# Second tile mixed up to v's norm ahead of the first FFN, later mixers in two halves

### What does this kernel compute?

```python
mod = silu(c) @ w_ada + b_ada                  # shift1, scale1, gate1, shift2, scale2, gate2
h = rms_norm(x, norm1_pre) * (1 + scale1) + shift1
z = h @ w_in                                   # 1536 columns: u 512, v 512, pooling 512
u, v = gelu(z[:, :512]), layer_norm(gelu(z[:, 512:1024]))
y_a = u * (causal 128x128 mix of v per head + b_spatial)
y_b = (trailing means of 2, 4, 8, 16 rows minus the row) @ w_pool, scaled
x = x + gate1 * rms_norm(concat(y_a, y_b) @ w_out, norm1_post)
h = rms_norm(x, norm2_pre) * (1 + scale2) + shift2
f = square(relu(h @ w_fc1)) @ w_fc2            # 1024 -> 4096 -> 1024
out = x + gate2 * rms_norm(f, norm2_post)
```

### What does the change do?

Tile 1's mixer up to v's norm (stages 1 to 7) runs ahead of the first FFN, woven into tile 0's mixer and ahead of `dve_late(1)`; its rest and the mixer of tile 2 run in the first FFN. From then on a mixer has two halves: stages 1 to 7 in steps 9 to 13 two tiles ahead, stage 8 to 11 in steps 1, 3 and 4 one tile ahead, 13 to 15 as before. Stage 6 is split into 6 (u), 7 (v and its norm) and 9 (pooling). The third late chunk is staged in `fc2buf` and not in `xb`, so the first slabs wait for VectorE's sums over it, and `w_fc1`'s second piece stands behind them in GpSimd's queue. More slabs are written back later (`WB`).

```diff
+WB = (3, 2, 4, 1, 3, 2, 4, 3, 3, 2, 4, 1, 3, 2, 4, 4)
+AHEAD2 = {9: (1,), 10: (3,), 11: (4,), 12: (5,), 13: (6, 9, 7)}
+AHEAD1 = {1: (8,), 3: (10,), 4: (11,)}
+NORM2 = {12: 13, 14: 14, 15: 15}
+FIRST = {1: ((1, 8),), 3: ((1, 10), (1, 11)), 6: ((2, 1),), 7: ((2, 3),), 8: ((2, 4),), 9: ((2, 5), (1, 13)),
+         10: ((2, 6), (2, 9), (2, 7), (1, 14)), 11: ((1, 15),), 12: ((2, 8),), 13: ((2, 10), (2, 11))}
+def stages(i, jp, nt):
+    if i == 0:
+        return FIRST.get(jp, ())
+    out = ()
+    if 3 <= i + 1 < nt:
+        out += tuple((i + 1, m) for m in AHEAD1.get(jp, ()))
+    if i + 2 < nt:
+        out += tuple((i + 2, m) for m in AHEAD2.get(jp, ()))
+    if i + 1 < nt and jp in NORM2:
+        out += ((i + 1, NORM2[jp]),)
+    return out
...
-        PAIR_HOME = ((4, 5, 6, 7), (0, 1, 2, 3), (8, 2, 3, 2))
+        PAIR_HOME = ((4, 5, 6, 7), (0, 1, 2, 3), (8, 9, 2, 3))
...
         def wb_tile(q):
-            return 1 + (q + q // 4) % 4
+            return WB[q]
...
@@ pool_slab
-            if G == 2:
-                e.wait_ge(S["p_ada"], NB)
+            if G < 4:
+                e.wait_ge(S["d_unit"], 19 if G < 2 else 21)
@@ gpsimd_program
-            e.wait_ge(S["p_ada"], NB - 1)
-            for G in range(2):
-                pool_slab(e, G)
             pool_mix(e, 0, 8)
             pool_fc1(e, 0)
+            pool_slab(e, 0)
+            pool_slab(e, 1)
             pool_fc1(e, 1)
-            pool_slab(e, 2)
-            pool_slab(e, 3)
-            pool_fc1(e, 2)
...
+                    elif n == 1:
+                        pool_slab(e, 2)
+                        pool_slab(e, 3)
+                        pool_fc1(e, 2)
-                    if n == 3:
+                    if n == 5:
                         pool_fc1(e, 3)
@@ tensor_program
             pe_mix(e, 0, 10)
             pe_mix(e, 0, 11)
+            pe_mix(e, 1, 4)
             pe_late(e, 0)
+            pe_mix(e, 1, 5)
+            pe_mix(e, 1, 6)
+            pe_mix(e, 1, 7)
             pe_mix(e, 0, 15)
             pe_late(e, 1)
...
-                    if n == 3:
+                    if n == 4:
                         pe_late(e, 2)
-                    if i + 1 < NT:
-                        pe_mix(e, i + 1, jp)
+                    for t, m in stages(i, jp, NT):
+                        pe_mix(e, t, m)
@@ vector_program
-            dve_late(e, 0, range(8))
             e.wait_ge(S["d_gp"], 4)
             dve_mix(e, step, 0, 10)
             dve_mix(e, step, 0, 11)
-            dve_late(e, 1, range(4))
+            dve_mix(e, step, 1, 1)
+            dve_mix(e, step, 1, 3)
+            dve_late(e, 0, range(8))
+            dve_mix(e, step, 1, 4)
+            dve_mix(e, step, 1, 5)
+            dve_mix(e, step, 1, 9)
+            dve_mix(e, step, 1, 7)
             dve_mix(e, step, 0, 13)
             dve_mix(e, step, 0, 14)
-            dve_late(e, 1, range(4, 8))
+            dve_late(e, 1, range(8))
             dve_modulation(e, 1)
             e.wait_ge(S["d_mc"], 4)
             dve_mix(e, step, 0, 15)
+            dve_late(e, 2, range(1))
+            dve_gate2_bias(e)
+            dve_late(e, 2, range(1, 4))
...
                     if i == 0 and jp == 1:
-                        dve_late(e, 2, range(8))
+                        dve_late(e, 2, range(4, 8))
```

More of the change, by code:

```diff
@@ L30, with begun_by, mixed_by @@
 FB = (4, 5)
+def stages(i, jp, nt):
[9 more added lines that the diff above has]
+    return out
+def begun_by(i, nt):
+    return min(i + 3, nt)
+def mixed_by(i, nt):
+    return 3 if i == 0 else min(i + 2, nt)
 class Count:
@@ L134, in stg4, with xs, hx @@
             return tmp[:, ti, :] if ti < 2 else vg[:, ti - 2, :]
-        def xs(slot, s):
-            return xb[:, slot, s * 1024:(s + 1) * 1024]
+        def xs(i, s):
+            return xb[:, i % 3, s * 1024:(s + 1) * 1024]
+        def hx(t):
+            return t if t < 2 else (t - 1) % 2
         top = [0]
@@ L162, in build @@
         scb = rl[:].rearrange("p a c -> p (a c)").rearrange("p (k m) -> p k m", k=8)
[L164 to L168, removed]
+        bada_row = tmp[0:1, :, :].rearrange("p a c -> p (a c)")
+        bada_row2 = gp2[0:1, :]
         mrow = pt[0:1, :, 0:256]
         def home8(slot):
-            if slot == 8:
-                return xb[:, 2, :]
+            if slot >= 8:
+                return fc2buf[:, 2 * slot - 16:2 * slot - 14, :, :].rearrange("p a j n -> p (a j n)").bitcast(F32)
             return fc1_flat[:, slot * 4096:(slot + 1) * 4096].bitcast(F32)
@@ L202, in fc1_home, with n2_banks @@
         def fc1_home(c):
-            return (c + 2) % 4
+            return (2, 3, 0, 1)[c]
+        def n2_banks(i):
+            return (2, 3) if i == 0 else MB
         def rows2(dram, i):
@@ L312, in sync_program @@
                         sp_store(e, i - 1, jp - 3)
-                    if jp == 6 and i + 2 < NT:
+                    if jp == 5 and i > 0 and i + 2 < NT:
                         sp_x_load(e, i + 2)
@@ L318, in sync_program @@
                 sp_store(e, NT - 1, s)
-            for sl in range(min(3, NT)):
+            for sl in range(3):
                 e.wait_ge(S["st_x%d" % sl], 32 * len(range(sl, NT, 3)))
@@ L382, in gpsimd_program, with pe_transposes, pe_norm1, pe_norm2 @@
                         pool_slab(e, n + 2)
-                    if n == 3:
+                    elif n == 1:
[3 more added lines that the diff above has]
+                    if n == 5:
                         pool_fc1(e, 3)
-                    if i + 1 < NT:
-                        pool_mix(e, i + 1, jp)
+                    for t, m in stages(i, jp, NT):
+                        pool_mix(e, t, m)
                 pool_slab(e, 16 * i + 18)
                 pool_slab(e, 16 * i + 19)
-        def pe_transposes(e, n, act_h, dve_h, act_t, dve_t, i):
+        def pe_transposes(e, pair, act_h, dve_h, done, i):
             for s in range(2):
                 e.wait_ge(S[act_h] if s == 0 else S[dve_h], i + 1)
[L395 to L399, removed]
                 for k in range(8):
-                    ins = e.transpose(out=bank_bf(MB[s])[:, k * 128:(k + 1) * 128],
+                    ins = e.transpose(out=bank_bf(pair[s])[:, k * 128:(k + 1) * 128],
                                       in_=hbf[:, s, k * 128:(k + 1) * 128], identity=ident[:])
-                ins.then_inc(S["p_tr"], 1)
+                ins.then_inc(S[done], 1)
+        def pe_norm1(e, t):
+            if t == 2:
+                e.wait_ge(S["d_gp"], 6)
+            elif t > 0:
+                e.wait_ge(S["d_gm"], 4 * t)
+            pe_transposes(e, MB, "a_h1", "d_h1", "p_t1", t)
+        def pe_norm2(e, i):
+            if i == 0:
+                e.wait_ge(S["d_gp"], 4)
+            elif i == 1:
+                e.wait_ge(S["a_vg"], 6)
+            else:
+                e.wait_ge(S["a_vg"], 2 * begun_by(i - 1, NT))
+                e.wait_ge(S["d_gm"], 4 * mixed_by(i - 1, NT))
+            pe_transposes(e, n2_banks(i), "a_h2", "d_h2", "p_t2", i)
         def pe_mix(e, i, m):
-            hT = hP[:, i % 2]
+            hT = hP[:, hx(i)]
             if m == 4:
-                pe_transposes(e, 1, "a_h1", "d_h1", "a_t1", "d_t1", i)
+                pe_norm1(e, i)
             elif m == 5:
@@ L428, in pe_mix @@
                     ins.then_inc(S["p_u"], 1)
+            elif m == 7:
                 for s in range(2):
@@ L435, in pe_mix @@
             elif m == 8:
+                if i > 1:
+                    e.wait_ge(S["a_t2"], i)
+                    e.wait_ge(S["d_t2"], i)
                 for s in range(2):
@@ L519, in pe_late @@
             else:
-                e.wait_ge(S["l_ba1"], 16)
+                e.wait_ge(S["d_gm"], 8)
                 for hf in range(2):
-                    cols = slice(hf * 512, (hf + 1) * 512)
-                    e.matmul(ps[:, MB[hf], :], lhsT=ones[:, :], rhs=acc[:, cols], start=True, stop=False)
-                    ins = e.matmul(ps[:, MB[hf], :], lhsT=ones[0:1, :], rhs=bada_row(1)[:, cols], start=False, stop=True)
+                    ins = e.matmul(ps[:, MB[hf], :], lhsT=ones[:, :], rhs=acc[:, hf * 512:(hf + 1) * 512],
+                                   start=True, stop=True)
             ins.then_inc(S["p_red"], 1)
@@ L563, in tensor_program @@
             pe_mix(e, 0, 6)
-            for n in range(9, 11):
-                pe_ada(e, n)
+            pe_mix(e, 0, 7)
+            pe_ada(e, 9)
+            pe_ada(e, 10)
             e.wait_ge(S["a_wsp"], 1)
@@ L597, in tensor_program, with hbf_free @@
                         pe_fc2(e, i, jp - 2)
-                    if n == 3:
+                    if n == 4:
                         pe_late(e, 2)
-                    if n == 4:
-                        e.wait_ge(S["d_gp"], 6)
-                    if i + 1 < NT:
-                        pe_mix(e, i + 1, jp)
+                    for t, m in stages(i, jp, NT):
+                        pe_mix(e, t, m)
                 pe_fc2(e, i, 14)
```

(159 more changed lines are left out.)

45 lines of the change are left out of this document (20 added, 25 removed).

### What does the profiler show before the change?

One profiled execution on the slowest core, in us unless ns is written; L12 is line 12 of the kernel. 1 busy time (PEld: TensorE's weight loads), 2 busy tenths in 40 slices (PEclk: granted clock), 3 DMA queues, 4 the chain that ended last, 5 costly groups with the idle time before them and its releaser, 6 DMA issues.

```text
span 1383.8 us, 26778 instructions; the slowest of 8 cores (1374.2 to 1383.8 us)
## 1 busy us (share of the span) xinstructions
PE 1289.6 (93%) x8738; PEld 859.2 (62%) x8882; DVE 715.0 (52%) x1909; ACT 514.3 (37%) x1123; POOL 357.9 (26%) x360
## 2 busy tenths in 40 slices
PE   5893479999999999999999999999999999999996
PEld 1462246666767676766667676767676766767674
DVE  1357323646546564646474655556465646455421
ACT  0111212535344343425253534434352535353321
POOL 1010113443333323222222222232222222222231
PEclk9885668999999999999999999999999999999998
DMA  9999985899979686644445453535354443544353
GB/s 224 292 282 236 203 168 77 142 174 150 190 153 197 129 196 147 189 123 142 148 122 165 126 153 122 168 108 164 118 173 126 140 153 120 157 135 121 118 176 105
DMA packets 89755, 219.03 MB, mean 158 GB/s; under 512 B 5906, under 2 KB 6162, under 8 KB 85780
## 3 DMA queue, kind: packets, MB, share of 16 engines
q1 hardware_dynamic: 72180, 174.16, 41.2%
q0 software_dynamic: 17440, 43.16, 21.5%
HBM read 235.29 MB, written 25.17 MB: 188 GB/s over the span
## 4 chain that ended last, share of the span: by engine, by line
PE 90%; DMA 4%; DVE 3%; issue 2%; ACT 0%; SPq 0%; DVEq 0%; POOL 0%; ACTq 0%; POOLq 0%
PE ps L593 32%; PE ps L472 31%; PE ps L452 8%; PE ps L426 4%; PE ps L416 4%; PE ps L432 4%; DMA fc_sb<-wada 2%; PE ps L401 2%; PE ps L494 1%; DMA fc_sb<-wadb 1%; PE ps L488 1%; DVE fc_sb L905 1%; DMA fc2buf<-w_fc 1%; PE ps L440 1%; DVE xb L905 1%
## 5 line engine op out<-in xcount | busy, mean ns | idle before, releaser
L593 PE MATMUL ps<-hP,fc_sb 128*128 128x256 bf16 x4096 | 489.9, 275 | 4.2 <-ACT hP L618 4.2
L379 POOL TENSOR_TENSOR hid<-rl 128x512 bf16<-128x512 f32 x256 | 273.6, 1069 | 794.2 <-ACT rl L708 788.7
L472 PE MATMUL ps<-fc2buf,hid 128*128 128x512 bf16 x1936 | 468.3, 381 | 7.2 <-POOL hid L379 0.8
L593 PEld LDWEIGHTS ps<-hP,fc_sb 128*128 128x128 bf16 x4096 | 402.3, 99 | 92.3 <-issue 7.0
L472 PEld LDWEIGHTS ps<-fc2buf,hid 128*128 128x128 bf16 x2048 | 200.5, 98 | 194.0 <-issue 9.3
L708 ACT ACTIVATE rl<-ps 128x512 f32<-128x512 f32 x256 | 153.5, 600 | 389.3 <-PE ps L593 386.5
L452 PE MATMUL ps<-w_out_sb,yT 128*128 128x512 bf16 x496 | 118.3, 388 | 8.4 <-DVE tmp L860 7.4
L618 ACT ACTIVATE hP<-ps,mc 128x128 bf16<-128x128 bf16 x256 | 92.9, 467 | 60.8 <-PE ps L401 51.2
L452 PEld LDWEIGHTS ps<-w_out_sb,yT 128*128 128x128 bf16 x512 | 50.7, 99 | 70.9 <-issue 14.3
L673 ACT ACTIVATE junk<-ps 128x512 bf16<-128x512 f32 x64 | 38.2, 597 | 145.4 <-PE ps L452 145.4
L757 DVE TENSOR_SCALAR hP<-ps,mc 128x128 bf16<-128x128 bf16 x256 | 67.5, 336 | 44.1 <-PE ps L401 43.0
(11 more groups left out here) (95 smaller groups left out, 1007.5 us busy)
## 6 DMA issues: line engine op xcount, KB each, us to landing
fc2buf<-fc2s SPq DMA_DIRECT2D x200, 512.0 KB, 4.4
fc2buf<-w_fc POOLq DMA_DIRECT2D x56, 512.0 KB, 8.0
xb<-x SPq DMA_DIRECT2D x16, 1024.0 KB, 8.0
out<-xb SPq DMA_DIRECT2D x32, 512.0 KB, 6.5
fc_sb<-wada SPq DMA_DIRECT2D x12, 1024.0 KB, 38.0
fc_sb<-wadb SPq DMA_DIRECT2D x11, 1024.0 KB, 21.9
fc_sb<-w_fc POOLq DMA_DIRECT2D x4, 2048.0 KB, 24.7
fc2s<-fc2buf SPq DMA_DIRECT2D x16, 512.0 KB, 7.5
```

Source lines behind the costliest of these rows:

```text
L379: e.tensor_tensor(out=hid[:, jp % 3, :], in0=rl[:, jp % 2, :], in1=rl[:, jp % 2, :], op=ALU.mult).then_inc(S["g_hid"], 1)
L472: ins = e.matmul(ps[:, 2 * s + hf, :], lhsT=hid[:, jp % 3, jj * T + s * 128:jj * T + (s + 1) * 128], rhs=fc2buf[:, sl, jj, hf * 512:(hf + ...
L593: ins = e.matmul(ps[:, FB[jp % 2], jj * T:(jj + 1) * T], lhsT=fc1_sb[:, fc1_home(jp // 4), k, (j % 8) * 128:(j % 8 + 1) * 128], rhs=h2T[:, ...
```

### How fast was the old version?

| what | before |
|---|---|
| median of 3 runs | 1423.93 us |
| profiled execution, its own time | 1385.53 us |
| its span (slowest core) | 1383.8 us |
| TensorE busy | 1289.6 us, 93% |
| VectorE / ScalarE / GpSimd busy | 715.0 / 514.3 / 357.9 us |
| chain that ended last | TensorE 90%, DMA 4%, VectorE 3% |
| longest wait of TensorE | 24.3 us, gate2's sum (L523) for VectorE L905 |
| one `w_fc1` piece (2048 KB), issue to landing | median 24.7 us |
| one host slab of `w_fc2` (512 KB) | median 8.0 us |
| tile 1's x, issued at 98.95 us | lands 19.7 us later |
| first / second FFN begins | 143.1 us / about 263 us |

### Did it help?

The edit cost 9.7% of the run time.

The changed kernel takes 1521.37 us (median of 4 runs, 1515.95 to 1628.27), 1.0971 times the time before (95% interval 1.0913 to 1.1029): clearly slower.

A forecast was written before the change was run, and what follows sets the result against it. TensorE alone was taken to bound the kernel from the second tile on, with full DMA engines in the first 263 us. First FFN 29 us lost, 19 won, about 10 us on 1385: 1394 us, 8 in 10 between 1360 and 1420.

The forecast's parts named there:

- the two halves, one and two tiles ahead, should change nothing by themselves: Later tiles: TensorE alone sets 75.15 us a tile, so mixer halves placed elsewhere cost the same; no gain or loss.
- 17 us of work and 10 us of waits: VectorE ahead of the first FFN: tile 1's norm, pooling and v's norm precede late sums; start 173 us, from 143.13.
- three pieces and 16 slabs: Copies for the first FFN, after idle DMA: 14.7 MB in queue order, 72 to 92 us; FFN ends near 292 us.
- at its pace again: From the second tile on, TensorE runs back to back at full clock, 75.15 us a tile.
- The other side: First FFN: if copies keep up and the 32 us pause for gate2 shrinks, it ends near 260 us; about 1363 us total.

### Why was the prediction wrong?

**The main cause.** The forecast was 1394 us, 8 times in 10 between 1360 and 1420. The kernel became slower by 137 us (spans of the slowest core), for the greater part because two results that TensorE needs came too late out of VectorE's queue around the end of each tile. With the two halves of the mixer placed as they are, the pooling and v's norm of the tile after next go ahead of the second norm's rows, and the FFN's own norm and residual go ahead of the spatial mix's eviction. TensorE waited 2.52 us for the first and 3.30 us for the second in each of 13 tiles, and behind 21 of these 26 pauses its clock fell, so that a tile took 83.96 us and not 75.22. Moving the spatial mix and the output product two steps later and the second norm's rows ahead of v's norm, with no work removed (the mended order, in what follows), brought some 1520 us down to 1413.61 us. Each of the two moves alone brought it to 1451.69 and 1450.31 us.

**The sum.** 13 tiles at 8.74 us are 113.6 us. The first FFN ends at 293.9 and not 262.9 us, with 18.5 us of later work already done (a whole mixer, 75.15 us less the 55.74 us of the last FFN before, which has none, without the 0.89 us of its second transposes): 12.5 us. The second FFN loses 10.8 us more on this core (53.4 us from its start to its step 12, where a later tile of the mended order takes 49.94 us with the second half of a mixer, which is 7.36 us). Together 136.9 us, and the spans differ by 137.3 us.

**The step that failed: "the two halves, one and two tiles ahead, should change nothing by themselves".** It was argued from TensorE being back to back in the later tiles before. That says that no result came late where the stages stood; it says nothing of places two tiles ahead. The order before had little to spare. VectorE's half of the second norm's rows began 2.3 us ahead of the transposes that need it (timelines of VectorE and TensorE before):

```profile
783.33 0.75 DVE L751 TENSOR_SCALAR hbf<-xb,sm 128x1024 bf16<-128x1024 f32 x1 [0.18 <-DVE sm L740]
...
785.65 1.06 PE L401 MATMUL ps<-ident_sb,hbf 128*128 128x128 bf16 x16
```

The change puts 13.5 us of other VectorE work (pooling and v's norm) in front of it. And a step without mixer work is 1.75 + 1.73 = 3.48 us by the chain of before: TensorE comes to the output product in step 3 some 10.9 us after a tile's end (two groups of the FFN's first product of 1.75 us each, two whole steps, 0.44 us for the spatial mix). In that time VectorE has the FFN's end to do (9.0 us), then the eviction (2.15 us), and then GpSimd its last product (1.16 us): 12.3 us, before any wait (VectorE began 1.6 us after the tile's end, when ScalarE's sums of squares were there). All these operations were in the trace before, at other places. The Trainium skill, "Perfetto Trace Analysis", section "Optimization Strategy", says to look for the gaps of the engine that one optimizes for and the semaphore behind each, and that one gap coming back again and again can mean too few buffers. Here the same two gaps came back 13 times, and no buffer was added to remove them: other places for the same work were enough to remove both, but for 0.7 us a tile.

**The clock.** The forecast had no term for it. Per tile, 5.82 of the 8.74 us are the waits; 2.92 us are matmuls behind them at the lower clock and lesser things. In the mended order, with pauses of 0.46 to 1.14 us, the granted clock was 1.00 from 350 to 1400 us.

**The first FFN: right, in part by luck.** It was to begin at about 173 us and began at 174.1; the `w_fc1` pieces were to be asked for at 135 and 180 us and were at 134.4 and 179.5; it was to end at 292 us and ended at 293.9. The reason, copies put off while the DMA engines were half idle and then in the order of one queue, was tested: with the second piece asked for ahead of the slabs that wait for VectorE, the first FFN ended 9.2 us earlier and the kernel 11.2 us, beside the mended order. But the terms of the forecast do not add up to its times. 17 us of work and 10 us of waits put the start at 170 us and not 173. Its copies (three pieces and 16 slabs, 72 to 92 us at 160 to 203 GB/s) are done by 252 to 272 us if they start at 180 us, and nothing was named for the 20 us or more up to 292. In the run the last of the 16 slabs landed at 283.8 us: the last four were asked for one at a time, between 252.9 and 277.0 us, in step with the FFN itself. And the 160 GB/s stands in no row that was given for it; after the change the two stretches from 175 to 245 us showed 157 and 167 GB/s.

**The second FFN: left out.** It was taken to be at its pace again. It runs into two things that the sum lacked: slabs that are still late (5.2 us of waits) and the x of the tile after next, whose buffer is free only when the first tile's output is stored (at 321.2 us; the x landed at 334.2 us). ScalarE waited 9.4 us for that x, and TensorE 3.2 us behind it. The loss differs between the cores, whose second FFN takes 76.0 to 82.8 us. This is read from the trace of the changed kernel and was not tried by itself.

**The other side.** 1363 us was named as the strongest way out, on the side of a gain. The risk lay on the side of a loss, in the part that had been set to zero. The forecast gave a loss of over 2% a chance of 0.26 and named no way to it, and the range ended 100 us too early.

### What carries over to other kernels?

When stages move in a software pipeline whose busiest engine has no gaps, ask of each result that it takes from another engine: what stands ahead of it in that engine's queue at its new place, how long that takes, and how many steps the busiest engine needs to get there. The work that ends a tile belongs in that queue too. Where a result is small and wanted soon, put it ahead of what is long and wanted late, before looking for less work.

### What did the runs show of the hardware?

Pauses of TensorE of 2.4 and 3.4 us, in a stretch that was otherwise full, were followed by a granted clock of 0.72 and 0.60, and 16 matmuls of 512 columns took 5.15 and 5.30 us instead of 3.45 us: such a pause cost half as much again as it lasted, or more. Pauses of 0.46 to 1.14 us in the mended order, 13 of them, left the clock at 1.00.

It did not fall so after every long pause. In the changed kernel it fell behind 21 of 26; behind the wait that ended at 1230.77 us the 16 matmuls took 3.61 us. With the output product two steps later it fell behind 5 of 13 pauses of 2.4 to 2.9 us, where the changed kernel had shown it behind 12 of 13 of the same length. So the length of a pause alone does not tell its price.

Cores of one execution can also differ ahead of the later tiles. In the changed kernel the granted clock from 70 to 105 us was 0.82 to 0.83 on cores 2, 3, 6 and 7 and 1.00 on the others; the first four ended their first FFN at 293.1 to 294.7 us, the others at 286.4 to 291.9 us. Which cores it is changes from run to run (6 and 7 alone with only the second norm's rows moved), so the first stages of two runs are to be compared on cores of like clock.
